# Weighting the expert rows once per pair, on VectorE, in a kernel for a decoder layer with 16384 single-neuron experts

## What was changed

ScalarE no longer makes the weight of each row by itself. It makes one gelu for both dots of a pair, and VectorE multiplies both by their gates in one instruction, behind the first dot of the next pair. ScalarE makes the diagonals of pair p - 1 at the start of its step p, before the gelu of pair p, where before they were made in step p - 1. The exponentials of the gates move into the same step, and the gates are normalised one step later.

```diff
--- before.py
+++ after.py
@@ -394,10 +394,10 @@
         h_parked = sem("h_parked")
         gate_in = sem("gate_in")
         gate_exp = sem("gate_exp")
-        gate_set = sem("gate_set")
         idx_set = sem("idx_set")
         rows_in = [sem(f"rows_in{s}") for s in range(RR)]
         dot_set = sem("dot_set")
+        ge_set = sem("ge_set")
         av_set = sem("av_set")
         ax_set = sem("ax_set")
         diag_set = sem("diag_set")
@@ -624,18 +624,16 @@
 
             def row_work():
 
-                def exp_gates(first):
-                    b, half = first // BLOCK_PAIRS, first % BLOCK_PAIRS // (BLOCK_PAIRS // 2)
-                    act.wait_ge(gate_in, 2 * b + half + 1)
-                    act.activation(gate[:, b % 2, halves(half)], gate[:, b % 2, halves(half)], ACT.Exp).then_inc(gate_exp, 1)
-
                 for _ in range(LEAD - 1):
                     yield
                 load_h(0)
-                exp_gates(0)
                 yield
                 for p in range(PAIRS + 5):
                     b, at_pair = p // BLOCK_PAIRS, p % BLOCK_PAIRS
+                    if p < PAIRS and at_pair % (BLOCK_PAIRS // 2) == 0:
+                        half = at_pair // (BLOCK_PAIRS // 2)
+                        act.wait_ge(gate_in, 2 * b + half + 1)
+                        act.activation(gate[:, b % 2, halves(half)], gate[:, b % 2, halves(half)], ACT.Exp).then_inc(gate_exp, 1)
                     if at_pair == BLOCK_PAIRS - 8 and b + 1 < BLOCKS:
                         load_h(b + 1)
                     if at_pair == 2 and b:
@@ -646,25 +644,18 @@
                     if at_pair == 4 and b:
                         act.wait_ge(out_set, b)
                         act.dma_start(out[(b - 1) * P:b * P, :], acc_v[:, (b - 1) % 2, :]).then_inc(out_stored[(b - 1) % 2], 16)
-                    if p < PAIRS:
-                        for r in range(2):
-                            n, k = 2 * p + r, 2 * at_pair + r
-                            act.wait_ge(dot_set, n + 1)
-                            act.activation(gelu[:, p % 4, r:r + 1], dots[:, p % 4, r:r + 1], ACT.Gelu_apprx_tanh)
-                            if k % (EXPERTS // 2) == 0:
-                                act.wait_ge(gate_set, n // (EXPERTS // 2) + 1)
-                            act.drain()
-                            act.activation(weight[:, p % 4, r:r + 1], gelu[:, p % 4, r:r + 1], ACT.Copy,
-                                           scale=gate[:, b % 2, k:k + 1]).then_inc(av_set, 1)
+                    if 1 <= p <= PAIRS:
+                        act.wait_ge(av_set, p)
+                        for n in (2 * p - 2, 2 * p - 1):
                             if n % ROWS_A_TURN < OWN:
                                 m = own_rows(n)
                                 if m >= DIAGS:
                                     act.wait_ge(mm_set, m - DIAGS + 1)
-                                act.drain()
                                 act.activation(diag[:, m % DIAGS, :], ident[:], ACT.Copy,
-                                               scale=weight[:, p % 4, r:r + 1]).then_inc(diag_set, 1)
-                    if p + 1 < PAIRS and (p + 1) % (BLOCK_PAIRS // 2) == 0:
-                        exp_gates(p + 1)
+                                               scale=weight[:, (p - 1) % 4, n % 2:n % 2 + 1]).then_inc(diag_set, 1)
+                    if p < PAIRS:
+                        act.wait_ge(dot_set, 2 * p + 2)
+                        act.activation(gelu[:, p % 4, :], dots[:, p % 4, :], ACT.Gelu_apprx_tanh).then_inc(ge_set, 1)
                     yield
 
             def folds():
@@ -1267,7 +1258,8 @@
                 dve.drain()
                 dve.reciprocal(grin[:, 0:HHALF], gsum[:, 0:HHALF])
                 dve.drain()
-                dve.tensor_tensor(g3, g3, grin[:, 0:HHALF].unsqueeze(2).to_broadcast([P, HHALF, TOPK]), ALU.mult).then_inc(gate_set, 1)
+                dve.tensor_tensor(g3, g3, grin[:, 0:HHALF].unsqueeze(2).to_broadcast([P, HHALF, TOPK]), ALU.mult)
+                dve.drain()
 
             def add_sums(b):
 
@@ -1296,7 +1288,7 @@
                 b = n // EXPERTS
                 if n % EXPERTS == ROWS_A_TURN - 1:
                     dve.wait_ge(h_in[b % 2], 16 * (b // 2 + 1))
-                dve.wait_ge(av_set, n + 1)
+                dve.wait_ge(av_set, n // 2 + 1)
                 if n >= ROWS_A_TURN:
                     dve.wait_ge(ax_set, n // ROWS_A_TURN)
                 dve.scalar_tensor_tensor(out=acc_v[:, b % 2, :], in0=rows[n % RR][:, D:2 * D],
@@ -1335,8 +1327,14 @@
                         finish(b - 1)
                     if 0 <= p < PAIRS:
                         product(2 * p)
-                        if at_pair % (BLOCK_PAIRS // 2) == 0:
+                    if 1 <= p <= PAIRS:
+                        if at_pair % (BLOCK_PAIRS // 2) == 1:
                             normalise_gates(b, at_pair // (BLOCK_PAIRS // 2))
+                        dve.wait_ge(ge_set, p)
+                        bb, k = (2 * p - 2) // EXPERTS, (2 * p - 2) % EXPERTS
+                        dve.tensor_tensor(weight[:, (p - 1) % 4, :], gelu[:, (p - 1) % 4, :], gate[:, bb % 2, k:k + 2],
+                                          ALU.mult).then_inc(av_set, 1)
+                    if 0 <= p < PAIRS:
                         product(2 * p + 1)
                     if 1 <= p <= PAIRS and (2 * p - 1) % ROWS_A_TURN >= OWN:
                         add_row(2 * p - 1)
```

## What the kernel has to compute

```python
def peer_ffn(hn, w_pq, sub_keys, u_experts, v_experts):
    ...
    best_s, best_pos = lax.top_k(cand_s, PEER_TOPK)
    experts = jnp.take_along_axis(cand_i, best_pos, axis=-1)
    gates = jax.nn.softmax(best_s, axis=-1).astype(hn.dtype)
    def block(args):
        xb, eb, gb = args
        u_sel = jnp.take(u_experts, eb, axis=0)
        a = jax.nn.gelu(jnp.einsum('td,thkd->thk', xb, u_sel)) * gb
        v_sel = jnp.take(v_experts, eb, axis=0)
        return jnp.einsum('thk,thkd->td', a, v_sel)
    ...
```

## Baseline

| | before |
|---|---|
| median of 3 runs | 3421.06 us (3420.72 to 3428.18) |
| the profiled execution | 3428.18 us, span 3426.4 us |
| busy: PE, DVE, ACT, POOL | 81%, 64%, 40%, 36% |
| mean DMA rate over the span | 364 GB/s |
| gathers (software queue) | 1073.81 MB, 76.3% of the 16 engines' span |
| first and last gather issued | 473.6 and 3402.4 us |

### One profiled run, no edit

The page is one execution under the profiler, slowest core; times in us unless marked ns, Lnnn a source line. Parts: engine busy times, 40 slices in busy tenths (PEclk is TensorE's granted clock), DMA queues, the critical chain, the costliest instruction groups (busy, mean ns, idle before and its releaser), DMA issues.

```text
span 3426.4 us, 29234 instructions
## 1 busy us (share of the span) xinstructions
PE 2763.8 (81%) x8208; PEld 1489.1 (43%) x8208; DVE 2176.9 (64%) x4668; ACT 1371.4 (40%) x3703; POOL 1224.1 (36%) x1051
## 2 busy tenths in 40 slices
PE   7988878788887789788888689798887866666666
PEld 7665455354334355454335355364334322222222
DVE  1121156876774778766775767766675787777766
ACT  1112123493533343573533332583533333333333
POOL 0000013443443344334443333334343444544553
PEclk9997989999998999899998899899998889889988
DMA  6322359999999999989999999989999999999998
GB/s 239 135 99 92 129 221 382 418 382 418 427 413 386 401 425 426 375 319 376 422 427 404 385 402 397 368 334 376 420 415 402 424 426 427 427 426 415 426 427 351
DMA packets 187458, 1247.42 MB, mean 364 GB/s; under 512 B 22048, under 2 KB 31264, under 8 KB 41376
## 3 DMA queue, kind: packets, MB, share of 16 engines
q0 software_dynamic: 147456, 1073.81, 76.3%
q1 hardware_dynamic: 36384, 154.98, 11.6%
q10 hardware_dynamic: 3456, 16.78, 1.2%
HBM read 1224.77 MB, written 20.71 MB: 364 GB/s over the span
## 4 chain that ended last, share of the span: by engine, by line
PE 42%; DMA 33%; DVE 9%; ACT 6%; issue 4%; POOL 3%; DVEq 2%; ACTq 1%; POOLq 0%; SPq 0%
DMA rows<-in_experts,idx 28%; PE ps L906 17%; PE ps L939 10%; PE ps L925 6%; POOL rows L608 3%; DMA wbuf<-in_w_conv 3%; DVE rows L1291 2%; DVE acc_v L1302 2%; PE ps L957 2%; PE ps L890 1%; ACT L767 1%; DMA wbuf<-in_w_pq 1%; PE ps L1091 1%; PE ps L970 1%; PE ps L975 1%
## 5 line engine op out<-in xcount | busy, mean ns | idle before, releaser
L608 POOL DMA_INDIRECT rows<-in_experts,idx x1024 | 1220.4, 1192 | 2178.0 <-PE ps L906 1175.8
L906 PE MATMUL ps<-rows,diag 128*128 128x512 f32 x3072 | 1584.8, 656 | 355.5 <-ACT diag L664 321.4
L1291 DVE CUSTOM_DVE_ANT_0 rows<-rows,hn 128x1024 f32<-128x1024 f32 x1024 | 1236.7, 1223 | 682.0 <-DMA rows<-in_experts,idx 666.0
L906 PEld LDWEIGHTS ps<-rows,diag 128*128 128x128 f32 x3072 | 616.2, 209 | 1165.1 <-issue 591.2
L653 ACT ACTIVATE gelu<-dots 128x1 f32<-128x1 f32 x1024 | 206.6, 202 | 1383.8 <-DVE dots L1291 1369.9
L939 PE MATMUL ps<-T,wbuf 128*128 128x256 f32 x1600 | 399.7, 403 | 95.0 <-DMA wbuf<-in_w_conv 47.8
L939 PEld LDWEIGHTS ps<-T,wbuf 128*128 128x128 f32 x1600 | 320.2, 202 | 197.0 <-DMA wbuf<-in_w_conv 53.5
L925 PE MATMUL ps<-wbuf,T 128*128 128x512 f32 x768 | 362.1, 610 | 18.8 <-ACT T L815 7.5
L664 ACT ACTIVATE diag<-ident,weight 128x128 f32<-128x128 f32 x768 | 308.5, 402 | 75.3 <-PE ps L906 11.9
L657 ACT ACTIVATE weight<-gelu,gate 128x1 f32<-128x1 f32 x1024 | 301.7, 295 | 74.8 <-DVE gate L1270 2.9
L1302 DVE SCALAR_TENSOR_TENSOR acc_v<-rows,weight,acc_v 128x1024 f32<-128x1024 f32 x256 | 327.7, 1280 | 1.6 <-ACT weight L657 1.6
(11 more groups left out here) (200 smaller groups left out, 1824.3 us busy)
## 6 DMA issues: line engine op xcount, KB each, us to landing
wbuf<-in_w_conv SPq DMA_DIRECT2D x24, 1024.0 KB, 10.0
wbuf<-in_w_o SPq DMA_DIRECT2D x16, 1024.0 KB, 9.0
wbuf<-cross_a SPq DMA_DIRECT2D x16, 1024.0 KB, 9.3
wbuf<-cross_b SPq DMA_DIRECT2D x16, 1024.0 KB, 9.1
wbuf<-in_w_pq SPq DMA_DIRECT2D x16, 1024.0 KB, 9.4
rows<-in_experts,idx POOLq DMA_INDIRECT x1024, 12.3
wbuf<-in_w_cq SPq DMA_DIRECT2D x8, 768.0 KB, 8.5
wbuf<-in_w_ckvr SPq DMA_DIRECT2D x8, 576.0 KB, 6.8
```

What stands on the lines that cost most here:

```text
L608: pool.indirect_dma_start(out=rows[n % RR][:], out_offset=None, in_=w["experts"][:, :], in_offset=bass.IndirectOffsetOnAxis(ap=idx[:, b % ...
L906: mm = pe.matmul(ps[:, 6 + half, :], diag[:, m % DIAGS, :], rows[n % RR][:, D + half * HALFC:D + (half + 1) * HALFC], start=(k == 0), stop ...
L1291: dve.tensor_tensor_reduce(out=rows[n % RR][:, 0:D], in0=rows[n % RR][:, 0:D], in1=hn[:, b % 3, :], scale=1.0, scalar=0.0, op0=ALU.mult, o ...
```

## A guess before measuring

The prediction took the DMA gathers to set the pace in the tail, and the loop between TensorE and ScalarE in the heads. 3421 us, less 22 in the heads, plus 6 at block boundaries, gave about 3405 us, range 3372 to 3442.

## On the chip

The edit cost 1.1% of the run time.

The changed kernel takes 3454.56 us (median of 4 runs, 3436.71 to 3483.33) against 3420.89 us before (4 runs, one more than in the table above). The ratio is 1.0112, with a 95% interval of 1.0082 to 1.0143: slower by 1.1%. (All 28 runs of the changed kernel on record have a median of 3459.6 us, 14 later runs of the kernel before 3429.4 us: 0.9%.) The profiled execution took 3463.16 us, with a span of 3461.4 us.

What follows compares the result with a forecast made beforehand.

Steps and rivals of the forecast that it cites:

- the one on the slots: Tail: slots held up to two arrivals (4.9 us) longer; eight turn over in 19.7 us, a landing takes 12.3, so DMA stays saturated.
- the block boundaries: At the eight block boundaries, normalising the gates now precedes the first weight; 6 us allowed in all.
- The heads gain about 22 us: Attention heads beside row work: one gelu, two gate products and drains fewer, 0.9 us per loop, 24 loops, about 22 us.
- the warning below: Between heads and tail: TensorE waits for later rows, delaying projections and releases; 1.5 us at some 40 stage changes; slower 0.26.

## Review

### Why the prediction was wrong

It forecast a gain of 16 us (3405 us, at most 3442) and the change costs 34 us. The step that failed is the one on the slots, the eight buffers for gathered rows: it said that a slot is held only up to two arrivals longer, so that the gathers keep the DMA saturated, and it put the longer hold at nothing, apart from 6 us at the block boundaries. The longer hold came with a loss of 17.5 us in the tail (the rows that are left after the last dense work) and of 48.5 us in the dense work outside the attention heads, against 31 us gained in the heads.

The main cause of the loss: the rows' buffers are given back too late, so that too few gathers are under way to keep the DMA busy. The weight of a pair of rows is made on VectorE behind work that has nothing to do with it: the next pair's first dot, which waits for that row to land, and in many steps a piece of the top-k (the choice of the experts for later rows, cut into pieces of 1 to 2 us). In the tail the time from a row's dot to its release went from 4.2 to 10.3 us where a piece stood ahead, the mean time of a gather from issue to landing fell from 12.8 to 9.6 us, and a row cost 2.61 us and not 2.50. In the nine projections that run beside rows, which took 38.8 us longer, the release came 9.5 us after the dot and not 7.0, and a landing took 10.9 us and not 12.7.

With that multiplication (and the normalising of the gates) moved to the head of VectorE's step, and everything else of the change kept, the kernel took 3400.8 us, 0.8% less than the kernel before beside it (3429.4 us); the release in the projections came after 7.9 us, a landing took 12.0 us, and their loss was gone. The other way round, the kernel before with six buffers for eight, and its order untouched, took 3630 us, 6% more: with two gathers fewer under way at most, the same work in the same order is slower.

Step by step:

- *The heads gain about 22 us, by 0.9 us in each of 24 loops, one for a pair of heads.* Right in kind, too small, and uneven: they gained 31 us (3.2, 22.3 and 5.5 in the three groups whose heads run beside rows). ScalarE's row step on the chain went from 3.2 to 1.9 us, which in eight loops would be about 10 us for each group, by estimate; two groups gained less, and the middle one more. Its largest piece is left as it was, the table load ahead of the gelu, 1.28 us. The Trainium skill, "ScalarE: Activation LUTs", section "What ACT_TABLE_LOAD costs", gives 1283 ns for the load, and this trace agrees (mean 1283 ns); it adds a drain of about 1380 ns for every switch, which the chain here does not show: the load starts 0.02 us after the diagonal's end, and the gelu 0.01 us after the load's.
- *In the heads TensorE's clock rose as well.* This the prediction did not have. Before, in one loop of the middle group, TensorE sat 1.68 us waiting for ScalarE's exponentials, and from 1465.5 to 1471.8 us it ran at a granted clock of 0.50, 1.2 GHz: the score's two matmuls took 2.08 us. In the changed kernel the granted clock is 1.00, 2.4 GHz, from 1450 to 1482 us, and the two take 1.13 us. The mean clock of that group's heads rose from 0.85 to 0.94, and TensorE's busy time in them fell from 131.8 to 116.1 us. The Trainium skill, "TensorE: Matmul & The Clock Gate", section "What's actually happening", says that a gate lets a part of the clock's pulses through depending on how busy the array has been; the trace agrees, with these two levels. No run took the clock's part and the shorter chain apart, so how much of the 31 us is the clock's stays open.
- *The tail stays saturated, since a slot is held only two arrivals longer.* This is the step that failed. It set a landing of 12.3 us and 4.9 us more of holding against the 19.7 us in which eight slots turn over, and left out that a row was held for 4.4 us after its dot already. In the tail the arrival by itself is as harmless as it said: in rows 64 to 120 of the last block, where no top-k piece is made, the time to release rose from 4.5 to 7.5 us and a row took 2.45 us, no more than before. But the multiplication also stands behind the top-k pieces, which the prediction did not look for in VectorE's order, and then the hold is 10.3 us for two rows of four. The tail lost 17.5 us. When the pieces were moved to the end of the step, the loss moved with them, from one half of a block (147 us to 141) to the other (140 to 148).
- *The longer hold costs nothing beside the dense work.* The sum had no term for it, only the warning below. This is where most of the loss lies, 48.5 us, 38.8 of it in the nine projections. How much of that belongs to the dot and how much to the top-k piece was not separated. With the pieces moved to the end of the step, where they stand ahead of the next step's multiplication, the projections took 706.2 us; with the multiplication ahead of both, 694.9 us, and 693.6 before the change.
- *The eight block boundaries cost 6 us in all.* Not confirmed: over the 16 rows on either side of a boundary the changed kernel fell behind by 5.6 and 1.1 us at the two boundaries of the tail, more than 0.75 us each, but with the loss by the top-k pieces in it. With the multiplication first in the step, where the gates' normalising stands at the boundary as well, it gained 1.4 us and lost 0.9.
- *On the other side, TensorE waits at each step for a row that arrives later, so that its projections and the releases fall behind, by 1.5 us at each of some 40 stage changes, for about 3450 us.* The place was right: the nine projections lost 38.8 us. The number, beside the measured 3454.6 us, is luck: 40 times 1.5 us are 60 us, which on 3405 make 3465, and no run shows such a loss at each stage change. Of its two halves the runs speak for the release. With TensorE's additions one step later, so that it waited less for diagonals (551.5 us against 635.1 for its weight loads), the dense work did not recover but ended 58.6 us later still.

### What to carry to other kernels

When a small operation moves to another engine, read that engine's order around the place where it lands: all that stands ahead of it is added to the time for which its inputs' buffers are held, and an engine that is busy 64% of the time can still add microseconds to it. Before judging a longer hold by the mean, count how many transfers can stay under way: slots times the time per row, less the hold, is the time that is left for a transfer at most, and divided by the time per row it is the number of transfers. Here the change cost 1.1% with one small instruction at one place of the step, and gained 0.8% with it at another.

### What the runs showed of the hardware that was not expected

The time of a gather from issue to landing, divided by the time per row, is the number under way. Over stretches of 56 rows in the tail it was 5.1 in the kernel before (12.8 / 2.50), 4.6 with the weight first in the step (11.5 / 2.51), 4.2 in the last block of the changed kernel (10.2 / 2.45, its rows 64 to 120) and 4.1 with the top-k pieces last in the step (10.2 / 2.51), all at the full rate; at 3.7 (9.6 / 2.61, rows 0 to 56 of the changed kernel's block 6) a row took 5% longer, and with six slots, at 3.3 (8.8 / 2.66), 6% longer. So in this tail gathers of 1.05 MB needed about four under way on the mean to fill the DMA, though one of them can land in 5.4 us.
